# Expert blocks of 96, 64 and 32 slots: three large places in place of four, and two small ones

### What does this kernel compute?

```python
def moe_ffn(h, w_router, b_router, w_gate_up, b_gate_up, w_down, b_down):
    logits = (h @ w_router + b_router).astype(jnp.float32)
    top_val, top_idx = lax.top_k(logits, TOP_K)            # 4 of 32
    gate = jax.nn.softmax(top_val, axis=-1)
    ...
    def expert_block(args):
        tok, e = args
        gu = h[tok] @ w_gate_up[e] + b_gate_up[e]          # 1024 -> 2 x 1024
        return clamped_swiglu(gu) @ w_down[e] + b_down[e]  # 1024 -> 1024
    ...
    y = y * slot_w[:, None].astype(y.dtype)
    return jnp.zeros_like(h).at[slot_tok].add(y)
```

### What was edited?

BIG_AT loses position 26. Positions 1 and 25 become places with 32 slots, which take the two experts with the fewest tokens among 1 to 30. The count of extra blocks goes by the new sizes. In a small block TensorE does the gate-up and down products for one group of 32 in place of two; the down products put the four partial sums (two halves of the columns, two of the contraction) in four row groups, and the gate matrix, written by VectorE four times side by side, adds them up in the combine. The VectorE and ScalarE steps of the activation keep their size.

```diff
-BIG_AT = (5, 12, 19, 26)
+BIG_AT = (5, 12, 19)
+SMALL_AT = (1, 25)
+N_SMALL = len(SMALL_AT)
...
-N_OVER = -(-(NT * P - MAIN) // MAIN)
+N_OVER = -(-(NT * P - SUB) // MAIN)
...
-    small = [p for p in range(1, NE - 1) if p not in BIG_AT]
-    rank_at[small] = 1 + N_BIG + np.arange(len(small))
+    rank_at[list(SMALL_AT)] = NE - 2 - np.arange(N_SMALL)
+    others = [p for p in range(1, NE - 1) if p not in BIG_AT + SMALL_AT]
+    rank_at[others] = 1 + N_BIG + np.arange(len(others))
...
+        step(nc.vector.tensor_scalar(over, rank, NE - 1.5 - N_SMALL, None, ALU.is_gt))
+        step(nc.vector.scalar_tensor_tensor(over, rank, NE - 1.5, over, ALU.is_lt, ALU.mult))
+        step(nc.vector.scalar_tensor_tensor(big, over, float(SUB - MAIN), big, ALU.mult, ALU.add))
...
+        def small_block(i):          # VectorE
+            for t in range(NT):
+                last = nc.vector.tensor_scalar(gate_of[:, t, :].rearrange("p (s n) -> p s n", s=4),
+                                               slot_ids[:, 1, 0:SUB].unsqueeze(1).to_broadcast([P, 4, SUB]), pos_at[:, t, i:i + 1],
+                                               gate_at[:, t, i:i + 1], ALU.is_equal, ALU.mult)
+            last.then_inc(S["small_gates"], 1)
+            expert_block(i)
...
+        def small_block(i, s):       # TensorE
+            pe.wait_ge(S["block_ready"], i + 1)
+            bias_products((0,))
+            pe.wait_ge(S["xT_ready"], i + 1)
+            for n in range(8):
+                unit_here_moe(i, n)
+                gate_up_products(i, n, (0,)).then_inc(S["unit_used"], 1)
+                if n < NT:
+                    combine(i - 1, n)
+                elif n == 4:
+                    pe.wait_ge(S["z_added"], i * NT)
+                    pe.wait_ge(S["small_gates"], s + 1)
+                    turn_gates(gate_of).then_inc(S["slots_turned"], 1)
+            for n in range(8, MOE_UNITS):
+                if n == 10:
+                    gather_next(i)
+                unit_here_moe(i, n)
+                if n in (8, 10):
+                    pe.wait_ge(S["actT_ready"], i * 2 + (n - 8) // 2 + 1)
+                narrow_down_products(n, 0, ps[:, YB, :]).then_inc(S["unit_used"], 1)
```

More of the change, by code:

```diff
@@ L350, in build @@
             "block_ready gathered xT_ready head_done slots_turned glu_ready lin_ready gu_emptied sig_done gsg_ready act_ready actT_ready "
-            "y_copied z_done z_added more_gathered more_xT_ready more_gates more_turned more_slots_ready "
+            "y_copied z_done z_added more_gathered more_xT_ready more_gates more_turned more_slots_ready small_gates "
             "more_glu_ready more_lin_ready more_gu_emptied more_sig_done more_gsg_ready more_act_ready more_actT_ready more_copied "
@@ L446, in fori_runs @@
         first = 1
-        for n, p in enumerate(BIG_AT):
-            yield first, p, n
+        for p in sorted(BIG_AT + SMALL_AT):
+            yield first, p, ("big", BIG_AT.index(p)) if p in BIG_AT else ("small", SMALL_AT.index(p))
             first = p + 1
-        yield first, NE - 1, None
+        yield first, NE - 1, (None, None)
     items = attention_items()
@@ L931, in _ @@
         first_block(0)
[L932 to L935, removed]
+        for lo, hi, (kind, n) in fori_runs():
+            if lo < hi:
+                with a.Fori(lo, hi) as i:
+                    expert_block(i)
+            if kind == "big":
                 big_block(hi, n)
+            elif kind == "small":
+                expert_block(hi)
         expert_block(NE - 1)
@@ L1381, in _ @@
         first_block(FIRST)
[L1382 to L1385, removed]
+        def small_block(i):
[4 more added lines that the diff above has]
+            last.then_inc(S["small_gates"], 1)
+            expert_block(i)
+        for lo, hi, (kind, n) in fori_runs():
+            if lo < hi:
+                with v.Fori(lo, hi) as i:
+                    expert_block(i)
+            if kind == "big":
                 big_block(hi, n)
+            elif kind == "small":
+                small_block(hi)
         def add_gated(i):
@@ L1804, in down_products, with narrow_down_products @@
             return ins
-        def more_down_products(n, out):
+        def narrow_down_products(n, g, out):
             w = moe_place(n).rearrange("p (k c n) -> p k c n", k=2, c=2)
@@ L1812, in more_down_products @@
                     q = 2 * c + k
-                    ins = nc.tensor.matmul(out[q * SUB:(q + 1) * SUB, :], a_of(kt0 + k, 2), w[:, k, c, :], start=(n == 8), stop=(n == 11))
+                    ins = nc.tensor.matmul(out[q * SUB:(q + 1) * SUB, :], a_of(kt0 + k, g), w[:, k, c, :], start=(n == 8), stop=(n == 11))
             return ins
@@ L1944, in big_block @@
                 down_products(n, ps[:, YB, :])
-                more_down_products(n, ps[:, YX, :]).then_inc(S["unit_used"], 1)
+                narrow_down_products(n, 2, ps[:, YX, :]).then_inc(S["unit_used"], 1)
         pe.wait_ge(S["bias_ready"], 1)
@@ L1957, in _ @@
         more = None
-        for lo, hi, n in fori_runs():
+        for lo, hi, (kind, n) in fori_runs():
             if more is not None:
@@ L1961, in _ @@
                 lo += 1
-            with pe.Fori(lo, hi) as i:
-                expert_block(i)
-            if n is not None:
+            if lo < hi:
+                with pe.Fori(lo, hi) as i:
+                    expert_block(i)
+            if kind == "big":
                 big_block(hi, n)
-            more = n
+            elif kind == "small":
+                small_block(hi, n)
+            more = n if kind == "big" else None
         expert_block(LAST, following=False)
```

### What did one profiled run look like?

The page is one execution under the profiler, slowest core; times in us unless marked ns, Lnnn a source line. Parts: engine busy times, 40 slices in busy tenths (PEclk is TensorE's granted clock), DMA queues, the critical chain, the costliest instruction groups (busy, mean ns, idle before and its releaser), DMA issues.

```text
span 1323.0 us, 35242 instructions
## 1 busy us (share of the span) xinstructions
PE 1246.1 (94%) x15244; PEld 657.0 (50%) x15244; DVE 468.1 (35%) x1092; ACT 180.8 (14%) x466; POOL 72.5 (5%) x120
## 2 busy tenths in 40 slices
PE   4798899996999999999999999999999999999995
PEld 1696566684444444444444444444444444444442
DVE  0113355445333332333333233333233333323337
ACT  1123444403200000000000000000000000000003
POOL 2006112250000000000000000000000000000000
PEclk9899799997999999999999999999999999999998
DMA  9835197561899999999999999999999999999991
GB/s 324 321 128 189 52 307 247 172 238 48 321 405 422 422 421 360 382 421 422 422 422 419 346 421 422 421 423 420 397 379 421 422 423 422 419 355 421 422 421 78
DMA packets 77794, 459.66 MB, mean 347 GB/s; under 512 B 9124, under 2 KB 10804, under 8 KB 27712
## 3 DMA queue, kind: packets, MB, share of 16 engines
q1 hardware_dynamic: 69552, 437.98, 82.3%
q0 software_dynamic: 5072, 13.60, 3.2%
q10 hardware_dynamic: 3088, 6.84, 1.6%
HBM read 456.11 MB, written 3.19 MB: 347 GB/s over the span
## 4 chain that ended last, share of the span: by engine, by line
PE 82%; DVE 9%; issue 2%; ACT 2%; DMA 1%; DVEq 0%; ACTq 0%
PE ps L1787 37%; PE ps L1802 9%; PE ps L1828 8%; PE ps L1769 7%; PE ps L1502 5%; PE ps L1715 3%; PE ps L1464 3%; DVE gate_of L1316 2%; PE ps L1671 1%; PE ps L1447 1%; DVE sig L1332 1%; DVE lin L1335 1%; PE ps L1759 1%; ACT sig L884 1%; DVE glu L1329 1%
## 5 line engine op out<-in xcount | busy, mean ns | idle before, releaser
L1787 PE MATMUL ps<-ring,xT 128*32 128x256 f32 x6528 | 385.2, 381 | 0.8 <-DVE xT L1250 0.8
L1787 PEld LDWEIGHTS ps<-ring,xT 128*32 128x32 f32 x6528 | 198.2, 110 | 190.8 <-issue 77.4
L1802 PE MATMUL ps<-more_ring,aT 128*32 128x512 f32 x2048 | 232.7, 592 | 0.0
L1350 DVE TENSOR_TENSOR acc<-acc,ps 128x1024 f32<-128x1024 f32 x93 | 113.6, 1221 | 304.4 <-PE ps L1828 250.0
L1802 PEld LDWEIGHTS ps<-more_ring,aT 128*32 128x32 f32 x2048 | 66.8, 110 | 126.1 <-issue 115.0
L1787 PE MATMUL ps<-more_ring,xT 128*32 128x256 f32 x2176 | 124.3, 379 | 0.0
L1769 PE MATMUL ps<-hq,token_of 128*32 128x256 f32 x1632 | 96.5, 384 | 14.0 <-DVE gate_of L1316 13.9
L1828 PE MATMUL ps<-y_blk,gate_slots 64*128 64x512 f32 x384 | 108.1, 640 | 1.3 <-ACT y_blk L900 0.8
L884 ACT ACTIVATE sig<-glu 128x256 f32<-128x256 f32 x72 | 29.2, 405 | 539.0 <-DVE glu L1329 539.0
L1329 DVE TENSOR_SCALAR glu<-ps 128x256 f32<-128x256 f32 x72 | 29.2, 406 | 202.2 <-PE ps L1787 202.2
L1787 PEld LDWEIGHTS ps<-more_ring,xT 128*32 128x32 f32 x2176 | 70.1, 110 | 47.3 <-issue 1.6
(11 more groups left out here) (296 smaller groups left out, 875.0 us busy)
## 6 DMA issues: line engine op xcount, KB each, us to landing
ring<-in_moe_w SPq DMA_DIRECT2D x192, 1024.0 KB, 10.6
more_ring<-in_moe_w SPq DMA_DIRECT2D x192, 1024.0 KB, 12.1
ring<-in_ada_w SPq DMA_DIRECT2D x24, 1024.0 KB, 7.0
ring<-in_in_w SPq DMA_DIRECT2D x6, 960.0 KB, 13.6
latT<-in_cache_lat_t POOLq DMA_DIRECT2D x8, 512.0 KB, 3.9
lat<-in_cache_lat POOLq DMA_DIRECT2D x8, 512.0 KB, 4.4
ring<-in_out_w SPq DMA_DIRECT2D x4, 1024.0 KB, 6.5
x<-in_x_in ACTq DMA_DIRECT2D x3, 512.0 KB, 13.9
```

Of the source, the lines that this page charges most:

```text
L1350: nc.vector.tensor_tensor(acc[:, t, :], acc[:, t, :], z_pair(t), ALU.add).then_inc(S["z_added"], 1)
L1787: ins = nc.tensor.matmul(out.rearrange("p (a n) -> p a n", a=8), xT[:, g, 2 * j + k, :], w[:, k, :, q, :], start=False, stop=(j == 3 and k ...
L1802: ins = nc.tensor.matmul(out[q * SUB:(q + 1) * SUB, :], a_of(kt0 + k, g), w[:, k, c, :], start=(n == 8 and k == 0), stop=(n == 11 and k == 1))
```

### What were the times without the change?

| | before |
|---|---|
| time, median of 3 | 1324.83 us |
| profiled execution | 1324.94 us, span 1323.0 us |
| TensorE busy | 1246.1 us (94%) |
| VectorE busy | 468.1 us (35%) |
| transfers | 459.66 MB, mean 347 GB/s |
| TensorE's share of the chain that ended last | 82% |
| gate-up, first line of its matmuls (L1787) | 329.6 to 1298.7 us of the span |
| sigmoids (L884) | 72: two for each of 32 blocks, two more for each of four 96-slot blocks |
| transfers in 1110 to 1140 us, 1140 to 1170, 1170 to 1200 | 420, 399, 370 GB/s |
| transfers in 1290 to 1323 us | 78 GB/s |

### What was predicted before the run?

TensorE was taken to set the pace, the weight stream close behind. Savings of 14.9 + 18.6 = 33.5 us less 5.9 us of new waiting gave 27.6 us saved: 1297.2 us, range 1287 to 1309.

### Did it help?

Faster: a run takes 1.7% less time than it did.

| | before | after |
|---|---|---|
| time, median | 1324.61 us (1324.06 to 1324.83) | 1301.68 us (1300.81 to 1303.0) |
| ratio to before, 95% interval | | 0.9829 [0.9815, 0.9843] |
| span of the profiled execution | 1323.0 us | 1299.3 us |
| TensorE busy | 1246.1 us | 1214.0 us |
| mean transfer rate | 347 GB/s | 354 GB/s |

The change saves 22.9 us. 70 sigmoids are two for each of 32 blocks and two more for each of three large ones: no extra block ran, so all experts fit their places.

What follows compares the result with a forecast made beforehand.

Steps and rivals of the forecast that it cites:

- The large place: Dropping one 96-slot block: it and the block behind it take 14.9 us of TensorE above two ordinary ones, saved once.
- The small block's size: Each 32-slot block drops 10.9 us of TensorE products and bias, but hides 1.5 us less VectorE preparation: 9.3 us each.
- the stream gives part back: Behind place 19 the weight stream cannot catch up, so 5.9 us of new waiting comes in the last blocks.
- the lead of the last weight unit: At the kernel's end, the last unit, landing near 1292.5 us, was about 13 us ahead of its use.
- its two terms: At the end: the last unit's lead of about 13 us, and the stream coming at most 14.6 us earlier.
- position 1 is paid from idle transfer time: The small block at position 1 uses idle transfer time around the 96-slot blocks at 5 and 12.
- The way to the other side: An expert too large for its place adds an extra block at the end: about 1330 us; chance of slower 0.15.

### Why was the prediction partly right?

The forecast was 27.6 us saved; 22.9 came.

**What made the kernel faster.** It went from 1324.61 to 1301.68 us, 22.9 us less (ratio 0.9829 [0.9815, 0.9843]). TensorE set the pace, and two of the three parts take work off it where the weight stream can keep up. The 96-slot place less, alone, took the kernel to 1310.67 us, 14.3 us less. The small place at position 1 on top of that took it to 1303.48, 7.2 us less; in the trace its block and the next are 9.04 us shorter. The small place at position 25 added nothing that can be told apart: 1301.68 with it, 1303.48 without, overlapping intervals, and the same profiled span of 1299.3 us. Behind place 19 no large block follows, the stream runs without a pause at 29.8 us per block, and TensorE's saving turns into waiting for weights. With the second small place at 8 in place of 25, ahead of two large ones, the same arithmetic and bytes took 1297.03 us.

**What the large place cost.** The lead of the last weight unit (from its last bytes to its use) was 10.0 us before. With the large place less alone it was about 1 us, and with the small place at position 1 as well 1.7. So the large place's saving was paid mostly out of the lead, the small place at 1 was not, and behind place 19 less than 2 us were left to win.

**The large place: right.** The forecast was 14.9 us; the traces have 14.92 for a large block and the next above two ordinary ones, and 14.3 in the times.

**The small block's size: right at position 1, too large at 25.** The forecast was 9.3 us each, from halved products less a longer wait for VectorE. (Half of eight units of 1.93 us is 7.7 us, not the 7.5 counted; with it the sum is 9.6.) At position 1 it was 9.04, and the gather's wait grew to 2.17 us, close to the forecast 0.45 + 1.5. At 25 it was 7.16: behind the same wait the granted clock was 0.50 for some of the gather, which took 4.48 us in place of 2.80. The forecast had no term for this.

**That the stream gives part back: right in kind, its size too small.** The forecast was 5.9 us of new waiting in the last blocks. In the trace blocks 27 to 30 are 3.97 us longer than ordinary ones, and the stretch from the last gather to the end is 3.30 us longer than before. The term that was mis-sized is the lead of the last weight unit, put at 13 us. In the kernel before, the timeline of TensorE from 1304.3 us on has the last of the four down units:

```profile
1304.02 1.90 PE L1802 MATMUL ps<-more_ring,aT 128*32 128x512 f32 x16
```

and the stretch table shows weights still moving at 1293 us:

```profile
1292.00:1293.00 1.00, 1.00 (x24) 0.52 (x16) 0.78 (x3) 0.42 (x1) 0.00 (x0) 1.00 0.39 164
1293.00:1294.00 1.00, 1.00 (x19) 0.56 (x15) 0.93 (x3) 0.23 (x1) 0.00 (x0) 1.00 0.14 49
1294.00:1295.00 1.00, 1.00 (x27) 0.57 (x23) 1.00 (x2) 0.25 (x1) 0.00 (x0) 1.00 0.00 0
```

The lead was thus 10 us: 1304.0 less 1294. The forecast had the landing at 1292.5 us, 1.5 too early, and with its 13 us the use at 1305.5, 1.5 too late. In the changed kernel the last unit is used at 1280.62, the moment that its wait ends, 23.4 us earlier than before. That is the lead of 10 us and about 14 us by which the stream itself came earlier (its last bytes at 1294 before and at 1280 after), close to the 14.6 forecast, less the 0.6 us from the last bytes to the use. Once the stream sets the end, its two terms are the whole sum: 13 + 14.6 gave the 27.6 us forecast, 10 + 14 - 0.6 gives the 23.4 of the trace. What TensorE lost at position 25 then costs nothing more. By the forecast's own terms the small place at 25 was worth 3.4 us: 27.6 with it, 24.2 of TensorE without it. The medians differ by 1.8 us, within their intervals.

**That position 1 is paid from idle transfer time: right.** The stretch of 510 to 540 us moved 318 GB/s before and 420 after:

```profile
510.00:540.00 30.00, 29.68 (x407) 13.99 (x403) 7.33 (x14) 1.97 (x4) 0.00 (x0) 1.00 0.85 318
510.00:540.00 30.00, 29.55 (x403) 13.76 (x395) 9.91 (x21) 2.39 (x5) 0.00 (x0) 1.00 1.01 420
```

**A term left out.** The table of extra blocks has three more VectorE steps. TensorE waits for it in block 0, 1.05 us in place of 0.15, and that block took 32.15 us in place of 31.26. The forecast put it at nothing.

**The way to the other side: it did not come.** An expert too large for its place would have added a block; 70 sigmoids say that none ran.

The Trainium skill, Perfetto Trace Analysis, section Optimization Strategy, says that a kernel can have regimes in which the most-contended engine changes, and that interleaving them can help. The case agrees: ordinary and small blocks load the stream more (29.8 us, against 28.58 of TensorE for an ordinary block and 19.7 for a small one, 48.32 less an ordinary block), large blocks load TensorE more (39.2). The small block moved from position 25 to 8 made the kernel 4.65 us faster.

### What carries over to other kernels?

When two resources run within a few per cent of each other (28.58 us of TensorE and 29.8 us of transfers per block here), a saving on one is worth its time only where the other has idle time still ahead of it, or a lead left to spend; lay light blocks ahead of heavy ones, not behind the last. The time from issue to landing, stretch by stretch, shows how much of the buffers' allowance is spent: it grew from 14.8 us (1050 to 1080 us) to 25.7 (1110 to 1140 us) before the first wait for weights, at 1156 us. Read the lead of the last transfer from fine rows at both ends: here an estimate of it was 3 us off, most of the 4.7 us by which the forecast missed.

### What did the runs show of the hardware that was not expected?

A pause of TensorE of 2.17 us was in some places followed by a further loss. Behind the small block at position 25 the stretch table of the changed kernel has, for four microseconds:

```profile
1100.00:1104.00 4.00, 3.46 (x40) 1.87 (x44) 0.48 (x2) 0.00 (x0) 0.00 (x0) 0.64 1.01 420
```

That is a mean of the two levels, 2.4 and 1.2 GHz (the clock was 0.50 from 1101.5 to 1104.5 us); the gather took 1.68 us more. The same pause ahead of the same gather at position 1 cost nothing more in the three profiled kernels that have a small block there (21.45 to 21.46 us each), and the clock fell in all three that have one at 8 or 25. The pause of 1.05 us in block 0 was followed by a fall in three of five profiled kernels with the new table, at 1.6 us each: the first unit behind it took some 3.5 us in place of 1.93. What decides it was not tried. The Trainium skill, TensorE: Matmul & The Clock Gate, section Part 1: The HAM clock gate (the "warmup" mystery), says that the chip's look at TensorE's activity does not restart with the kernel and that the cold part varies from run to run; the falls in block 0, in some kernels and not in others with the same work, fit that.

In the changed kernel the weight stream held 420 to 423 GB/s in each stretch of 30 us from 1080 to 1260 us, with TensorE stalled or not. The Trainium skill, HBM Reference, section Specifications (TRN2), has about 425 GB/s for a core that streams alone, and the trace agrees. Only at its end, with units still waited for, did the rate fall: 344, 197, 180 and 98 GB/s in the four microseconds from 1276 us on.
